# Rows in an order of four blocks of 32 from the attention's output on, regrouped for the state-space layer on TensorE

## The diff under test

Position t = 8k + 2r + u now lies in tile u, partition 32r + k. ScalarE writes the attention's output in that order, x is loaded a second time in it, and the result is stored by eight DMAs in place of two. For the state-space layer 32 small products with an identity (32 rows by 32 columns of the array, 256 long) put the rows into four PSUM banks: half of them after the first half of the last combine, half after the second. VectorE multiplies by the norm's weight from PSUM; the row factor is applied when uT is copied from PSUM. The eight DMAs to ub go. The turn of the input map's last table moves into the last round of layer 0's experts, three of the four toe copies go to ScalarE, ScalarE takes the sums of squares, and all eight products of spread come after the turn of s_in, where four stood. The branch behind the experts is made by hand, with a hint. In the expert loop some waits move.

```diff
@@ -65,7 +65,8 @@
 LEAD = (Q - 1) * GC
 NT = Q
 SPREAD = (6, 4, 2, 0)
-COPIES = 2
+TOE_COPIES = 6
+REGROUP = (4, 5, 7, 0)
 FIRST_HEADS = 4
 
 WARM = {"start": 2, "choice": (5, 3), "ranks": 1, "regrouping": 2, "recurrence": 3, "last lags": 4}
@@ -185,18 +186,18 @@
         cosT = over("cosT", [P, JP, BLK, NK], extra_at)
         sinT = over("sinT", [P, JP, BLK, NK], extra_at + 4096)
         t_tmp = over("t_tmp", [P, ST * NK // 2], extra_at + 8192)
-        gather_l = at("gather_l", [P, TT, BLK, TT, GC], 1024)
-        chunk_of = at("chunk_of", [P, GC], 1280)
-        place_of = at("place_of", [P, Q], 1296)
-        rs_place = at("rs_place", [P, TT, Q], 1312)
-        rs_chunk = at("rs_chunk", [P, Q], 1328)
+        place_l = at("place_l", [P, TT, BLK, TT, GC], 1024)
+        chunk_of = at("chunk_of", [P, NK], 1280)
+        block_of = at("block_of", [P, BLK], 1312)
+        rs_chunk = at("rs_chunk", [P, TT, NK], 1600)
+        rsT = at("rsT", [P, NK], 1664)
         normw_b = at("normw_b", [P, 2 * P], 1344)
         decayT = over("decayT", [P, JP, BLK, NK], normw_at)
-        ub = at("ub", [P, Q, 2 * P], 2048)
-        uT = at("uT", [P, GJ, P], 2048)
-        uq = at("uq", [P, GJ, Q, GC], 4096)
-        s_in = at("s_in", [P, JP, 2, 2, NS], 4096)
-        z = at("z", [P, 2, 2, 512], 4096)
+        uq = at("uq", [P, GJ, Q, GC], 2048)
+        uT = at("uT", [P, GJ, P], 4096)
+        s_in = at("s_in", [P, JP, 2, 2, NS], 2048)
+        z = at("z", [P, 2, 2, 512], 2048)
+        squared = [at("squared0", [P, TT, 512], 6144), at("squared1", [P, TT, 512], 4096)]
         xk = at("xk", [P, 2, JP, BLK, NK], 6144)
         y2 = over("y2", [P, 2, Q, GJ // 2, GC], xnT_at)
         yT = at("yT", [P, KT, T], 0)
...
@@ -452,6 +453,10 @@
                         gate_up(layer, expert[gates[0]], 0, 0, slot_full[0])
                         gate_up(layer, expert[ups[0]], 0, 1, second_full[0])
                     sp.wait_ge(S.down_done, k0 + turn + 1 + layer)
+                    if turn == 2 * NO - 2 and layer == 0:
+                        sp.wait_ge(main.gath_done, 4 * NO)
+                        sp.dma_start(normw_b[:], norms[2].rearrange("(b o c) -> b o c", b=BLK, o=1).to_broadcast([BLK, 32, 2 * P]))\
+                          .then_inc(small_loaded, 16)
                     if turn == 2 * NO - 2:
                         for half, full in enumerate((down_full, None)):
                             for _, s in downs:
...
@@ -519,7 +524,16 @@
                         sp.dma_start(c_raw[:, r, :, dup, :], a[name][0].rearrange("(i g) c p -> (g c) i p", g=P // GC))\
                           .then_inc(maps_loaded, 16)
 
+            def load_regrouped():
+
+                sp.wait_ge(ms_ready, 1)
+                sp.wait_ge(tr_done, 4)
+                rows = a["x"][0].rearrange("(k r u) d -> r k u d", r=BLK, u=TT)
+                for r in range(BLK):
+                    sp.dma_start(x[NK * r:NK * (r + 1)], rows[r]).then_inc(x_loaded, 16)
+
             load_extra(0)
+            load_regrouped()
             for s in range(RING):
                 if s == RING - 1:
                     load_inputs_map()
@@ -544,17 +558,10 @@
                     sp.dma_start(dst[:, :, h, :], wout[:, :, h * D + s * WCOL:h * D + (s + 1) * WCOL])\
                       .then_inc(slot_full[s], 16)
 
-            sp.wait_ge(rows_ready, 3)
-            for b in range(BLK):
-                sp.dma_start(ub[32 * b:32 * b + 16], x[:, 0, 256 * b:256 * (b + 1)]).then_inc(ub_loaded, 16)
-            sp.dma_start(normw_b[:], norms[2].rearrange("(b o c) -> b o c", b=BLK, o=1).to_broadcast([BLK, 32, 2 * P]))\
-              .then_inc(small_loaded, 16)
-            sp.wait_ge(ub_loaded, 16 * 2 * BLK)
             load_wout(0)
             load_wout(1)
             sp.wait_ge(in_done, 4)
             load_wout(2)
-            sp.wait_ge(toe_done, NT)
             load_wout(3)
             sp.wait_ge(y_done, 2)
             for s in range(RING):
@@ -565,8 +572,10 @@
             other_windows(1)
             for tt in range(TT):
                 sp.wait_ge(xn_ready, 2 * 4 + tt + 1)
-                sp.dma_start(out[0, tt * P:(tt + 1) * P, :], xn[:, tt, :]).then_inc(out_stored, 16)
-            sp.wait_ge(out_stored, 16 * TT)
+                rows = out[0].rearrange("(k r u) d -> u r k d", r=BLK, u=TT)[tt]
+                for r in range(BLK):
+                    sp.dma_start(rows[r], xn[NK * r:NK * (r + 1), tt, :]).then_inc(out_stored, 16)
+            sp.wait_ge(out_stored, 16 * TT * BLK)
 
 
         @block.gpsimd
...
@@ -818,9 +827,10 @@
             chunk_inputs(3)
             pool.wait_ge(wb_stored, 48)
             chunk_outputs((3,))
-            pool.sem_inc(tables_ready, 1)
-
-            pool.wait_ge(ms_ready, 2 + 1)
+            pc(G_.tensor_copy(decayT[:].rearrange("p j b k -> p (j b) k"), d8.unsqueeze(2).to_broadcast([P, ST, NK])))
+            G_.memset(decayT[:, :, :, 0:1], 0.0).then_inc(tables_ready, 1)
+
+            pool.wait_ge(main.down_done, 2 * NO + 1)
             for l in (5, 3, 1):
                 G_.memset(toe(l, slice(0, GC * (Q - 1 - l))), 0.0)
             pool.wait_ge(xn_ready, 2 * 2 + 1)
@@ -841,6 +851,14 @@
                 act.wait_ge(rows_ready, 6)
                 nc.scalar.activation(xn[:, 0, :], x[:, 0, :], ACT.Square, accum_out=small[:, 0, 0:1]).then_inc(rms_ready, 1)
 
+            def chunk_squares(half):
+
+                for tt in range(TT):
+                    ins = nc.scalar.activation(squared[half][:, tt, :], x[:, tt, 512 * half:512 * (half + 1)], ACT.Square,
+                                               accum_out=small[:, (7, 0)[half], tt:tt + 1])
+                if half:
+                    ins.then_inc(rms_ready, 1)
+
             def norm_root(i):
                 act.wait_ge(ms_ready, i + 1)
                 nc.scalar.activation(small[:, 2, :], small[:, 1, :], ACT.Sqrt).then_inc(rms_ready, 1)
@@ -876,8 +894,10 @@
 
             def evac_o(hp):
                 act.wait_ge(o_done, hp + 1)
-                nc.scalar.copy(oT[:, hp, :].rearrange("p (t q) -> p t q", t=TT),
-                               ps[:, 7, 0:T].rearrange("p (t q) -> p t q", t=TT)[:, :, ::-1]).then_inc(o_evac, 1)
+                rows = ps[:, 7, 0:T].rearrange("p (t q) -> p t q", t=TT)[:, :, ::-1].rearrange("p t (k r u) -> p u r t k", r=BLK, u=TT)
+                for u in range(TT):
+                    ins = nc.scalar.copy(oT[:, hp, u * P:(u + 1) * P].rearrange("p (r t k) -> p r t k", r=BLK, t=TT), rows[:, u])
+                ins.then_inc(o_evac, 1)
 
             for s in range(1, RING + 1):
                 hp = HPS * (s - 1)
@@ -937,6 +957,11 @@
                     if r == 0 and p.layer == 0 and p.table == 3:
                         act.wait_ge(wb_stored, 16 * 2)
                         take_table(3)
+                    if p.layer == 0 and p.closes(r):
+                        act.wait_ge(tab_turned, 5)
+                        for b in range(4):
+                            ins = nc.scalar.copy(stage[:, b], ps[:, b, :])
+                        ins.then_inc(tab_evac, 1)
                     if not p.spill:
                         act.wait_ge(S.gu_done, p.k + r + 1)
                         nc.scalar.activation(sg[:, r, :], ps[:, GUB, 0:F], ACT.Silu).then_inc(S.silu_done, 1)
...
@@ -1013,38 +1039,43 @@
                                          ACT.Gelu_apprx_tanh).then_inc(gelu_done, 1)
 
             def take_outputs(h):
-                dst = yT[:].rearrange("p (b f) (k l) -> p f l b k", f=2, l=Q)[:, h]
+                dst = yT[:].rearrange("p (b f) (u r k) -> p f r u b k", f=2, u=TT, r=BLK)[:, h]
                 for b in range(2):
                     act.wait_ge(yT_turned, 2 * h + b + 1)
-                    nc.scalar.copy(dst[:, 4 * b:4 * (b + 1)],
-                                   ps[:, 4 + 2 * h + b, :].rearrange("p (l b k) -> p l b k", l=4, b=BLK)).then_inc(yT_evac, 1)
+                    src = ps[:, 4 + 2 * h + b, :].rearrange("p (r u b k) -> p r u b k", r=2, u=TT, b=BLK)
+                    for r in range(2):
+                        ins = nc.scalar.copy(dst[:, 2 * b + r], src[:, r])
+                    ins.then_inc(yT_evac, 1)
 
             layer_moe(0)
-            act.wait_ge(rows_ready, 3)
-            for b in range(BLK):
-                act.dma_start(ub[32 * b + 16:32 * (b + 1)], x[:, 1, 256 * b:256 * (b + 1)]).then_inc(ub_loaded, 16)
+            def copy_down(l):
+
+                down = GC * (Q - 1 - l)
+                step = P if l == 7 else 64 if l == 3 else 32
+                for r0 in range(0, P - down, step):
+                    nc.scalar.copy(toe(l, slice(r0 + down, r0 + down + step)), lags[r0:r0 + step]).then_inc(u_evac_a, 1)
+
+            act.wait_ge(main.x_added, 4 * (NO - 1) + 2)
+            chunk_squares(0)
+            act.wait_ge(main.down_done, 2 * NO + 1)
+            act.wait_ge(tab_evac, 8)
+            copy_down(5)
+            act.wait_ge(main.x_added, 4 * NO)
```

(219 more changed lines are left out.)

## The computation

```python
def s5_mixer(h, ...):                    # h = rms_norm(x, g), 256 positions x 1024
    u = h32.reshape(bsz, s, SSM_GROUPS, SSM_GROUP)      # 64 groups of 16 channels
    ...
    bu_re = jnp.einsum('blgc,gpc->blgp', u, bbar_re)
    bu_im = jnp.einsum('blgc,gpc->blgp', u, bbar_im)
    _, _, x_re, x_im = lax.associative_scan(_complex_affine_combine, (a_re, a_im, bu_re, bu_im), axis=1)
    y = (jnp.einsum('blgp,gcp->blgc', x_re, c_re) - jnp.einsum('blgp,gcp->blgc', x_im, c_im))
    y = y.reshape(bsz, s, D_MODEL) + d_skip * h32
    a, g = jnp.split(jax.nn.gelu(y) @ w_out, 2, axis=-1)
    return a * jax.nn.sigmoid(g)

for i in range(2):
    hn = rms_norm(h, norm_mix[i])
    h = h + (chunked_rel_attention(hn, ...) if i == 0 else s5_mixer(hn, ...))
    h = h + hierarchical_moe(rms_norm(h, norm_ffn[i]), ...)
return rms_norm(h, norm_final)
```

## The kernel as it stood

| | before |
|---|---|
| median of 3 runs | 739.24 us (734.32 to 740.09) |
| the profiled execution's own time | 733.35 us |
| its span | 731.5 us |
| TensorE busy | 631.2 us (86%) |
| VectorE / ScalarE / GpSimd busy | 200.4 / 131.3 / 186.8 us |
| mean granted TensorE clock | 0.949 |
| HBM read | 238.03 MB, 331 GB/s over the span |
| TensorE's share of the chain that ended last | 68% (DMA 20%) |

### One profiled run, no edit

One profiled execution on the slowest core, in us unless ns is written; L12 is line 12 of the kernel. 1 busy time (PEld: TensorE's weight loads), 2 busy tenths in 40 slices (PEclk: granted clock), 3 DMA queues, 4 the chain that ended last, 5 costly groups with the idle time before them and its releaser, 6 DMA issues.

```text
span 731.5 us, 13053 instructions
## 1 busy us (share of the span) xinstructions
PE 631.2 (86%) x5511; PEld 400.9 (55%) x5511; DVE 200.4 (27%) x508; ACT 131.3 (18%) x274; POOL 186.8 (26%) x223
## 2 busy tenths in 40 slices
PE   8999998999899988879696979999999799696483
PEld 6888886776456546556253645446664366253241
DVE  3234233164222022103005690125402013002004
ACT  3121222232021012011002532004211012010001
POOL 1001120250799998770951000021000000000000
PEclk9999999999998999989899999999999899899888
DMA  9997847546999999999998966975698999999992
GB/s 315 351 291 211 331 105 230 241 170 243 415 397 391 393 424 412 391 423 421 422 401 259 282 195 252 421 304 202 250 419 348 424 420 419 422 419 421 422 401 96
DMA packets 87572, 244.23 MB, mean 334 GB/s; under 512 B 28020, under 2 KB 57940, under 8 KB 63572
## 3 DMA queue, kind: packets, MB, share of 16 engines
q1 hardware_dynamic: 85668, 237.50, 84.3%
q0 software_dynamic: 1056, 5.24, 2.0%
q10 hardware_dynamic: 784, 0.57, 0.6%
HBM read 238.03 MB, written 4.22 MB: 331 GB/s over the span
## 4 chain that ended last, share of the span: by engine, by line
PE 68%; DMA 20%; SPq 3%; ACT 3%; issue 2%; DVE 2%; POOL 0%; DVEq 0%; POOLq 0%; ACTq 0%
DMA ring<-in_moe_w_down 14%; PE ps L1878 10%; PE ps L1628 8%; PE ps L2141 8%; PE ps L1918 7%; DMA ring<-in_moe_w_up 6%; PE ps L1763 6%; PE ps L1938 4%; PE ps L1631 4%; PE ps L1692 4%; PE ps L1608 3%; SPq L460 2%; PE ps L1759 2%; PE ps L1833 1%; PE ps L1825 1%
## 5 line engine op out<-in xcount | busy, mean ns | idle before, releaser
L1878 PE MATMUL ps<-ring,xg 128*32 128x256 f32 x1904 | 128.7, 412 | 31.2 <-DMA ring<-in_moe_w_gate 15.9
L1878 PEld LDWEIGHTS ps<-ring,xg 128*32 128x32 f32 x1904 | 70.4, 118 | 84.2 <-issue 56.2
L1918 PE MATMUL ps<-ring,hidT 128*32 128x512 f32 x488 | 64.4, 647 | 15.9 <-DMA ring<-in_moe_w_down 10.7
L1938 PE MATMUL ps<-y_sb,pickT 128*128 128x512 f32 x128 | 59.5, 605 | 4.0 <-DVE y_sb L1408 2.4
L1628 PE MATMUL ps<-xnT,ring 128*128 128x256 f32 x256 | 57.8, 382 | 1.1 <-ACT xnT L852 0.8
L2141 PE MATMUL ps<-ring,yT 128*128 128x512 f32 x128 | 56.3, 595 | 2.4 <-ACT yT L1019 1.8
L1376 DVE TENSOR_TENSOR hid<-sg,ps 128x256 f32<-128x256 f32 (+1 forms) x18 | 7.2, 399 | 170.8 <-ACT sg L942 159.6
L1628 PEld LDWEIGHTS ps<-xnT,ring 128*128 128x128 f32 x256 | 47.8, 190 | 9.0 <-issue 1.0
L1763 PE MATMUL ps<-pick,xn 128*128 128x256 f32 x192 | 44.0, 382 | 0.0
L1918 PEld LDWEIGHTS ps<-ring,hidT 128*32 128x32 f32 x488 | 16.4, 117 | 48.5 <-issue 41.1
L2141 PEld LDWEIGHTS ps<-ring,yT 128*128 128x128 f32 x128 | 23.8, 190 | 32.9 <-issue 32.9
(11 more groups left out here) (353 smaller groups left out, 842.5 us busy)
## 6 DMA issues: line engine op xcount, KB each, us to landing
ring<-in_moe_w_up SPq DMA_DIRECT2D x59, 1024.0 KB, 16.9
ring<-in_moe_w_gate SPq DMA_DIRECT2D x59, 1024.0 KB, 12.4
ring<-in_moe_w_down SPq DMA_DIRECT2D x53, 1024.0 KB, 17.0
ring<-in_attn_w_qkv SPq DMA_DIRECT2D x11, 1024.0 KB, 12.0
ring<-in_moe_w_down SPq DMA_DIRECT2D x16, 512.0 KB, 17.3
ring<-in_ssm_w_out SPq DMA_DIRECT2D x8, 1024.0 KB, 9.0
ring<-in_attn_w_o SPq DMA_DIRECT2D x4, 1024.0 KB, 7.1
chunk_inputs<-turned POOLq DMA_DIRECT2D x3, 1024.0 KB, 11.4
```

The lines of the kernel that those rows point to most:

```text
L1878: ins = mm(ps[CAP * h:CAP * (h + 1), GUB, F * half:F * (half + 1)], p.xg[:, c, CAP * (ROUND * r + h):CAP * (ROUND * r + h + 1)], w, start= ...
L1918: ins = mm(ps[CAP * h:CAP * (h + 1), DNB + b, :], hidT[:, r, j, CAP * h:CAP * (h + 1)], w, start=(j == 0), stop=(j == FT - 1), tile_positi ...
L1938: ins = mm(ps[:, u, :], p.pickT[rows, r, tt * P:(tt + 1) * P], y_sb[rows, r, 512 * b:512 * (b + 1)], start=(r == 0), stop=(r == p.rounds - 1))
```

## Timing with the edit

Faster: a run takes 1.3% less time than it did.

| | before | after |
|---|---|---|
| median | 739.09 us (734.32 to 744.43, 6 runs) | 729.2 us (727.29 to 731.8, 6 runs) |
| ratio, 95% interval | | 0.9868, 0.9821 to 0.9914 |
| the profiled execution's own time | 733.35 us | 727.56 us |
| its span | 731.5 us | 725.8 us |
| TensorE busy | 631.2 us | 636.8 us |

The kernel became 1.3% faster, 9.9 us by the medians. So the traces serve to read stretches, and the medians to price whole parts.

A forecast was written before the change was run, and what follows sets the result against it. TensorE was taken to bound the kernel where the change acts, with short waits for its feeding engines. Terms -5 + 2 + 3.4 + 2.5 + 0.3 = +3 us gave 741 us, between 733 and 748; within 1%: 0.65.

The forecast's parts named there:

- the forecast's +3: Whole program: the sum of all predicted savings and costs, +3 us, within 1% of the kernel before.
- The price of the regrouping: Around layer 0's last combine: each half, 32 instructions, 6.9 us one after another, 1.7 if four overlap; taken as 4.5.
- The stretch from the last combine to the first input product: From the start of layer 0's last combine to the first input-map product: 21.2 us becomes 16.3, about 5 less.
- the 3.5 us of idle time in front of the turned table: Inside the 21.2 us stretch before: 3.5 us in front of the turned table, not among what the stretch holds afterwards.
- The moved turn of the table: The input map's last table is turned elsewhere, on a warmer engine: it comes back as 2 us.
- Four more products of spread: After the turn of s_in: cost 3.4 us, with no slack behind which they hide.
- The eight stores: Result's issues at the end: eight take about 6 us against 1.54 for two, ending the program about 2.5 later.
- Split copies: The split copies of oT and yT add about 0.3 us.

## Afterwards

### Why the prediction was wrong

It forecast 741 us, no change within 1%. The kernel took 729.2 us against 739.09, faster by 1.3%. The outcome has two causes of similar size: a moved wait (4.2 to 4.7 us), and the rest of the change (5.1 us net). In the rest the gain is the regrouping with the work that moved around it. It cut the time from the last combine of layer 0 to the first product with the input map from 21.2 to 14.4 us; the price that the forecast gave it, 4.5 us for each half of the 32 small products, was 1.1 and 1.9 in the trace. Put back beside the products, the copy by DMA that they replace cost 7.0 us (736.25 us; 4.7 to 5.5 against the changed kernel with the output projection's loads held back as well) and brought the 21 us back. The wait is one of TensorE's in the first octet of experts, with nothing to do with the rows: its move alone in the kernel before it gave 4.2 us (ratio 0.9943, 0.9909 to 0.9977), and put back into the changed kernel it cost 4.7.

The copy had to go for the gain in that stretch, but the runs do not show that this was enough. In the kernel before, VectorE worked on sums of squares, row factors and toe matrices (the matrices of products within a chunk) until 1.32 us before its weighing, and the chain that ended last went through those row factors, the spread products and ScalarE's copies for the toe matrices. The change moved that work as well: squares to ScalarE, the row factor behind the turn to uT, spread behind the input products. How the gain divides between the copy and these moves was not measured.

Point by point:

- **The moved waits were left out of the sum.** The prediction read nothing of the expert stages, as if the moved waits there were neutral. The trace before had TensorE idle for 3.56 us at 187 us, released by VectorE's evacuation of the constants. The diff moves the wait for it behind the next gate products, and that was worth 4.2 to 4.7 us. I had not looked at the first octet. This step alone turns the forecast's +3 into about -1. Other waits moved too and were not tried alone.
- **The price of the regrouping was put at 4.5 us for each half; it is 1.1 and 1.9.** I took the neighbours in the order, which share a tile of the array, as a reason against overlap. In the first half 32 instructions took 1.08 us, 34 ns each, against about 0.22 us for one by itself (an estimate: half of one of 512 columns in spread, eight of which take 3.45 us). On average six ran side by side. Their starts come in four groups of eight, one for each row of tiles: the eight start within 0.1 us, and one group follows the other after 0.22 to 0.24. By the Trainium skill (TensorEngine Tiling (Array Packing), Key Properties) different tiles load weights and multiply in parallel; the 1.08 us for 32 instructions on eight tiles agree. Every product four times in a row lost most of it: 38.9 us for a half. The first half is nearly free besides: it runs while VectorE scales the last down products (0.75 us) and moved the combine's start by 0.1 us. So the two halves were put 7 us too high (9.0 against 0.1 and 1.85).
- **The stretch from the last combine to the first input product was put at 16.3 us; it is 14.4, or 14.5 with the first half's delay, which the 16.3 contain.** That this is close is luck. I counted the 3.5 us of idle time in front of the turned table as gone. It is not: behind the branch TensorE still stands 4.5 us ahead of the second half (2.1 with the projection's loads held back), and that half then runs at a granted clock of 0.59. The branch's hint did not remove the gap. And from the second half's end to the first input product are 6.2 us, where I had 4.5, an estimate from no row. So an error of 7 us in the regrouping was mostly hidden by one of nearly 4 in the gap and one of 1.7 behind it. And I gave the old stretch to TensorE with short waits, though VectorE's row factors and ScalarE's copies were on its chain, with the copy by DMA close behind.
- **The moved turn of the table was put at +2 us; it costs about 3.** With the turn moved and the copy kept, the kernel took 741.68 us (3.1 us more; ratio 1.0042, 1.0004 to 1.0081, so 0.3 to 6.0 us), and the last combine began 4.1 us later than before. It gave nothing back behind it, as the stretch stayed at 21.1 us: the turn had run while TensorE would have waited for VectorE's row factors, and TensorE then stood 8.59 us for them.
- **Four more products of spread (they make the toe matrices) were put at +3.4 us, with nothing to hide behind.** Right: 6.88 against 3.45 us, and the lead fell from 7.1 to 3.7 us.
- **The eight stores were put at +2.5 us.** The lead fell by 1.6 us at the end. Their issues took 3.64 us together, where I had reckoned with about 6 (0.77 us each, from two that VectorE's work on the second tile had spread out; each of them was busy for 0.35, and each of the eight for 0.42).
- **Split copies were put at +0.3 us.** For yT it went the other way: four copies of 1.11 us became eight of 0.39, and the lead grew by 0.8. That the new order of their writes made them cheaper is likely and was not tried.
- **Idle time of TensorE in the own-chunk products** fell from 2.9 to 0.5 us. I did not foresee it. With the projection's loads held back it was 3.8 us. Its cause stays open, and so does how much of the 9.9 us it is.
- **The frame.** The forecast compared with the median before, rightly, but the stretches came from an execution 6 us faster than that median; the traces' difference (5.7 us) is smaller than that of the medians (9.9). One candidate for the rest: two kernels with the old copy (the wait moved alone, the turn moved alone) have 3.0 and 3.4 us of idle time of TensorE inside the products with the input map, which neither the profiled execution of before nor those of the kernels with the regrouping have. Whether the slower executions of before have it, no trace shows.

By the ratios the change divides into three steps: the moved turn +3.1, the wait -4.7, and the rest -8.2 (from the kernel with only the turn moved, 1.0042, to the changed kernel without the wait's move, 0.9931), in all -9.8 us. They add up because they are steps of one chain of kernels, so the sum is no check. The rest holds the regrouping, the moved work, the other waits and the eight stores together.

### What to carry to other kernels

Before moving work out of a stretch, follow every path that ends near its end, not only the busy engine's: here moving 3.6 us of TensorE's work out changed nothing, as TensorE then waited for VectorE's row factors. The name of the last releaser is not enough either: VectorE's weighing was released by a DMA 11 us after the last addition, but VectorE had waited only 0.57 us for it, having worked almost until then. Read every line of a diff against the idle times of the stage it touches, also the lines that look like tidying: a moved wait was worth about as much as the feature. Small identity products on eight tiles of the array cost a sixth of their serial time in the order used here; measure the order that you use, for with each product repeated four times most of the gain was lost.

### What the runs showed of the hardware

The regrouping's 32 instructions, 32 by 32 on the array and 256 long, took 34 ns each in runs of four on one tile, at a granted clock of 1.00. In runs of sixteen, at the same clock, the first dozen started 216 ns apart and the first 22 took 179 ns each. As that series went on, with TensorE busy throughout and doing nothing else, the granted clock fell to 0.50, which is 1.2 GHz, and stayed there until the series ended.

Idle times of TensorE with no releaser shift by microseconds between kernels that run the same instructions: 4.5 and 0.5 us in the changed kernel, 2.1 and 3.8 with the output projection's loads held back, 1.8 and 0.5 with the copy put back. The larger of each pair of the first two falls where the loads keep the DMA engines at 89% or more; two other runs had 1.2 and 2.2 us with DMA nearly idle, and the kernel before 3.5 and 2.9 us with DMA busy for 30% and 40%. That the instructions come late is a guess, and no run shows it. With a hint placed ahead of the branch behind the experts TensorE still stood 4.5 us behind it, where it had stood 3.5 without one.
